# Routing gates of an expert layer: one plain four-byte matmul of 128 columns a token in place of two rounded parts side by side

## The edit

`gate_t` holds the gate itself (F32, one number a token and choice), and the split into two rounded parts goes, with its wait. `hot_i` and `hot_j` become F32; `hot_j` has 128 columns a token, made by one `tensor_scalar` with two per-partition numbers. The matmul has 128 columns of unrounded operands. `gate_tokens` reads the gates where the matmul left them: one copy into `gm` in place of the second sum, and the multiplication takes them straight out of PSUM, so the first sum and the wait behind it go.

```diff
-        gate_t = place("gate_t", [P, T, 2], 2048, F32R)
+        gate_t = place("gate_t", [P, T], 2048)
         HOTS = 2
-        hot_i = place("hot_i", [P, HOTS, P], 4096, F32R)
-        hot_j = place("hot_j", [P, HOTS, 2, P], 4096 + 512 * HOTS, F32R)
+        hot_i = place("hot_i", [P, HOTS, P], 4096)
+        hot_j = place("hot_j", [P, HOTS, P], 4096 + 512 * HOTS)
...
-            V.tensor_copy(gate_t[:, :, 0], ps[:, 6, 0:T]).then_inc(gate_split, 1)
-            dve.wait_ge(gate_split, 1)
-            V.tensor_tensor(gate_t[:, :, 1], ps[:, 6, 0:T], gate_t[:, :, 0].bitcast(F32),
-                            ALU.subtract).then_inc(routed, 1)
+            V.tensor_copy(gate_t[:], ps[:, 6, 0:T]).then_inc(routed, 1)
...
-                    ins = V.scalar_tensor_tensor(
-                        out=hot_j[:, n], in0=iota_ps.unsqueeze(1).to_broadcast([P, 2, P]),
-                        scalar=j_t[:, t:t + 1],
-                        in1=gate_t[:, t, :].bitcast(F32).unsqueeze(2).to_broadcast([P, 2, P]),
-                        op0=ALU.is_equal, op1=ALU.mult)
+                    ins = V.tensor_scalar(hot_j[:, n], iota_ps, j_t[:, t:t + 1], gate_t[:, t:t + 1],
+                                          ALU.is_equal, ALU.mult)
...
-                parts = ps[:, 4 + m % 2, :].rearrange("p (t a j) -> p t a j", t=HOTS, j=P)
-                both = parts.rearrange("p t a j -> p t j a")
-                sums = ps[:, 7, P:(1 + HOTS) * P].rearrange("p (t j) -> p t j", j=P)
+                gates = ps[:, 4 + m % 2, 0:HOTS * P].rearrange("p (t j) -> p t j", j=P)
                 if m:
                     dve.wait_ge(gated_done, m)
-                chain.inc(V.tensor_reduce(sums[:, :, 0:j], both[:, :, 0:j], AX.X, ALU.add))
                 v = gm[:, j:NKEY, tokens_of(m)].rearrange("p j t -> p t j")
-                V.tensor_reduce(v, both[:, :, j:NKEY], AX.X, ALU.add)
-                chain.wait()
+                chain.inc(V.tensor_copy(v, gates[:, :, j:NKEY]))
                 v = gm[:, 0:j, tokens_of(m)].rearrange("p j t -> p t j")
-                V.tensor_tensor(v, sums[:, :, 0:j], v, ALU.mult).then_inc(gated_done, 1)
+                V.tensor_tensor(v, gates[:, :, 0:j], v, ALU.mult).then_inc(gated_done, 1)
...
-                    ins = plain(ps[:, 4 + half, 2 * n * P:2 * (n + 1) * P], hot_i[:, n, :],
-                                hot_j[:, n].rearrange("p a j -> p (a j)"), True, True)
+                    ins = plain(ps[:, 4 + half, n * P:(n + 1) * P], hot_i[:, n, :], hot_j[:, n, :],
+                                True, True)
```

More of the change, by code:

```diff
@@ L251, in build @@
         act_gated = sem("act_gated")
-        gate_split = sem("gate_split")
         gated_done, hh_done, hl_done = sem("gated_done"), sem("hh_done"), sem("hl_done")
```

## The program it belongs to

```python
def peer_ffn(xn, w_query, sub_keys, expert_down, expert_up):
    ...
    best_s, best_pos = lax.top_k(cand_s, PEER_TOPK)
    idx = jnp.take_along_axis(cand_i, best_pos, axis=-1)
    gates = jax.nn.softmax(best_s, axis=-1)
    ...
        u = expert_down[ib]
        act = jax.nn.gelu(jnp.einsum('tkd,td->tk', u, xb).astype(f32))
        vv = expert_up[ib]
        return jnp.einsum('tk,tkd->td', (gb * act).astype(vv.dtype), vv)
```

## The kernel as it stood

| what | value |
|---|---|
| median of 3 runs | 3045.9 us (3045.24 to 3046.08) |
| span of the profiled execution | 3043.0 us |
| TensorE (PE) busy | 3032.5 us, 15688 instructions |
| GpSimd (POOL) busy | 2540.3 us, 1980 instructions |
| ScalarE (ACT) busy | 1675.6 us, 2518 instructions |
| VectorE (DVE) busy | 1671.8 us, 2847 instructions |
| moved by DMA | 659.90 MB, mean 217 GB/s |

### Profiler output for the unedited kernel

The page is one execution under the profiler, slowest core; times in us unless marked ns, Lnnn a source line. Parts: engine busy times, 40 slices in busy tenths (PEclk is TensorE's granted clock), DMA queues, the critical chain, the costliest instruction groups (busy, mean ns, idle before and its releaser), DMA issues.

```text
span 3043.0 us, 48568 instructions
## 1 busy us (share of the span) xinstructions
PE 3032.5 (100%) x15688; PEld 2580.9 (85%) x15688; DVE 1671.8 (55%) x2847; ACT 1675.6 (55%) x2518; POOL 2540.3 (83%) x1980
## 2 busy tenths in 40 slices
PE   9999999999999999999999999999999999999999
PEld 8888888888888888788888888888888888888887
DVE  5478244444310033655732357167782269999899
ACT  5754544444444455544444444477774467777776
POOL 7888989999999999897788889988889988865554
PEclk9999999999999999999999999999999999999999
DMA  6554655555565565454445655555555589999997
GB/s 243 172 183 156 194 180 190 189 188 191 187 207 194 193 203 175 162 191 159 146 165 193 201 186 193 193 180 182 178 178 194 193 308 369 361 363 339 363 370 261
DMA packets 189529, 659.90 MB, mean 217 GB/s; under 512 B 22976, under 2 KB 28224, under 8 KB 189024
## 3 DMA queue, kind: packets, MB, share of 16 engines
q1 hardware_dynamic: 159168, 573.64, 54.1%
q0 software_dynamic: 20480, 67.15, 6.0%
q10 hardware_dynamic: 9760, 17.60, 1.8%
HBM read 649.92 MB, written 8.39 MB: 216 GB/s over the span
## 4 chain that ended last, share of the span: by engine, by line
PE 96%; DVE 1%; POOL 1%; issue 1%; DMA 1%; ACT 1%; SPq 0%; DVEq 0%; POOLq 0%; ACTq 0%
PE ps L2438 32%; PE ps L2442 16%; PE ps L2534 8%; PE ps L2541 8%; PE ps L2536 8%; PE ps L3082 3%; PE ps L3078 3%; PE ps L3083 3%; PE ps L3080 3%; PE ps L3079 3%; PE ps L2599 3%; POOL lo L621 1%; PE ps L2594 0%; PE ps L2660 0%; DMA raw<-in_stream 0%
## 5 line engine op out<-in xcount | busy, mean ns | idle before, releaser
L621 POOL TENSOR_TENSOR lo<-raw,hi 128x512 fp32r<-128x512 f32 x1656 | 2160.8, 1316 | 290.4 <-PE ps L2442 97.3
L2438 PE MATMUL ps<-xx,hi 128*128 128x512 f32 x4288 | 1425.6, 395 | 0.6 <-DVE xx L1353 0.2
L689 ACT ACTIVATE hi<-raw 128x1024 fp32r<-128x1024 f32 x826 | 871.3, 1060 | 874.4 <-PE ps L2442 417.8
L2442 PE MATMUL ps<-xx,lo 128*128 128x256 f32 x4288 | 1018.9, 279 | 0.0
L2442 PEld LDWEIGHTS ps<-xx,lo 128*128 128x128 f32 x4288 | 807.7, 188 | 96.6 <-POOL lo L621 0.6
L2438 PEld LDWEIGHTS ps<-xx,hi 128*128 128x128 f32 x4288 | 727.9, 188 | 89.6 <-DVE xx L1353 2.1
L2534 PE MATMUL ps<-hi,xx 128*128 128x512 f32 x608 | 240.9, 396 | 0.1
L2536 PE MATMUL ps<-hi,xx 128*128 128x512 f32 x608 | 237.0, 390 | 0.0
L3078 PE MATMUL ps<-hi,hg 128*128 128x512 f32 x504 | 196.3, 390 | 1.2 <-ACT hi L1309 1.2
L3079 PE MATMUL ps<-hi,hg 128*128 128x512 f32 x504 | 196.1, 389 | 0.0
L3080 PE MATMUL ps<-hi,hg 128*128 128x512 f32 x504 | 196.1, 389 | 0.0
(11 more groups left out here) (399 smaller groups left out, 4488.7 us busy)
## 6 DMA issues: line engine op xcount, KB each, us to landing
raw<-in_stream SPq DMA_DIRECT2D x955, 512.0 KB, 3.3
raw_up<-in_stream SPq DMA_DIRECT2D x128, 512.0 KB, 6.5
side_acts<-side ACTq DMA_DIRECT2D x32, 128.0 KB, 2.2
wg<-in_w_gates ACTq DMA_DIRECT2D x1, 2048.0 KB, 8.5
bias<-in_rpb ACTq DMA_DIRECT2D x8, 256.0 KB, 3.5
gbc<-in_gains ACTq DMA_DIRECT2D x2, 1024.0 KB, 5.4
spill<-hx ACTq DMA_DIRECT2D x4, 512.0 KB, 4.1
row<-in_stream,row_up POOLq DMA_INDIRECT x128, 7.8
```

The lines of the kernel that those rows point to most:

```text
L621: nc.gpsimd.tensor_tensor(lo[:, k % 2, n], raw[:, k, n], hi[:, k, n].bitcast(F32), ALU.subtract)\
L689: nc.scalar.activation(hi[:, k, :], raw[:, k, :], ACT.Copy).then_inc(hi_done, 1)
L2438: M.matmul(ps[:, b_, :], w_h, xx[:, i_].rearrange("p a t -> p (a t)"), start=first, stop=False)
L2442: return M.matmul(t_bank(b_), w_l, xh[:, i_, :], start=False, stop=last)
```

## A guess before measuring

TensorE, never idle in the gate stretch, was taken as the bound. The profiled span of 3043.0 us plus 20.4 for the gate matmuls made 3063.4, and 2.9 from span to median made 3066.3 us, range 3063.6 to 3070.5.

## Timing with the edit

Run time went up by 0.63%.

The changed kernel took a median of 3065.14 us (3064.11 to 3066.72, 4 runs) against 3045.99 us before (3045.24 to 3050.64, 4 runs): +19.2 us, ratio 1.0063 with a 95% interval of 1.0051 to 1.0076. The forecast was 3066.3, range 3063.6 to 3070.5. The profiled execution took 3064.11 us, its span 3062.3 us, 19.3 us longer than the span before.

A forecast was written before the change was run, and what follows sets the result against it.

The forecast's parts named there:

- The bound: Gate stretch, 1987 to 2281 us: TensorE has no idle time, so a change in a pair goes straight to the end.
- The term of the sum: Gate matmuls: 96 pairs go from 0.2335 to 0.446 us each, +20.4 us, all on the path.
- The isolated records: Gate pair: four plain records alone between rounded matmuls, which no row showed; taken at 0.446 us a pair.
- the keys' value: Key-score calls of the same shape and types: 0.2231 us a call, 0.446 us a pair, taken for the gate matmuls.
- Rival A: Gate matmuls: plain records overlap, 0.249 us a pair, 3047.4 us, from 64-partition records of 0.062 us; chance 0.04.
- rival B: Gate pairs: fixed 0.20 us for turning back to rounded operands, seen after a 64-partition group; +19.2 us, 3085.5; chance 0.04.
- B's last sentence: Weight loads: fast load off for F32 would mean slower loads; trace shows no difference, 186 to 193 against 187 to 192 ns.
- Rival C: Gate call stays one rounded pass, now of 128 columns, saving half of 0.117 us: -11.2 us, 3034.7; chance 0.02.
- VectorE's saving: VectorE's one-hots and reading of the gates: some 70 to 110 us less work, costing or giving the end nothing.
- The cover: A pair's one-hots are ready 1.35 us before TensorE wants them, growing to about 1.5, so VectorE's change stays hidden.

## Afterwards

### Why the prediction was right, point by point

- **The bound.** Right: TensorE had no idle time in the stretch before or after, and the pair's length went to the end one for one. VectorE's shorter reading alone moved the time by 0.01 us.
- **The term of the sum.** A pair was priced at 0.446 - 0.2335 = 0.2125 us and measured 0.215; 96 of them 20.4 and 20.6 us. The price came from rows of the same shape, so it held although the text did not say what in a call sets its cost. The runs say it: two loads of four-byte weights at about 0.11 us, with 64 columns as with 128. The Trainium skill, "TensorE: Matmul & The Clock Gate", section "LDWEIGHTS (loading the stationary operand)", prices a load in ns at its columns over 1.2, an estimated 107 ns for 128 columns. The trace nearly agrees, with 112 to 115 ns from load to load (a load's record lasts 187 to 193). The Trainium skill, "TensorE: Matmul & The Clock Gate", section "Back-to-back issue gap", which the prediction weighed, would with its 81 ns a matmul have given an estimated +39.7 us. That is not borne out: the change cost 19.2 us, and a call took 0.22 us, not 0.324.
- **The isolated records.** The open question, four plain records between rounded matmuls, came out at the keys' value of 0.446: 0.44 and 0.45 us in the chain, with 0.46 and 0.47 us for the wide matmuls behind them. Issuing them twice showed that no turnaround hides in it.
- **Rival A** (plain passes cheap) and **rival B** (turnaround) were both read from the same 64-partition group. A fell with the result, 0.11 us a record, and its ground was not the 64 partitions alone, at which a record cost as much. B fell with the run that issues each matmul twice; the run over half the partitions shows that a change of partitions costs as much as the excess behind that group. The loads that B's last sentence compares are four bytes wide on both sides, so they could show no difference; two-byte loads took 96 to 100 ns for their 186 to 193.
- **Rival C's price** was wrong: a rounded call of 128 columns was put at half of 0.117 us; it measured no gain at all. Had the type not changed, the time would have stayed at 3046, not gone to 3035.
- **VectorE's saving** was put at 70 to 110 us and is 52. Mainly two terms were mis-sized. The one-hots, "nearer half, since elements halve", at 0.26 us, measured 0.404 (0.477 before). And the copy that replaces the second sum costs as much as the sum did:

```profile
L2271 DVE COPY gm<-ps x96: 290/398/487, 1993.8 to 2298.9; 128x158 f32<-128x158 f32 x2, 128x156 f32<-128x156 f32 x2, 128x154 f32<-128x154 f32 x2, 128x152 f32<-128x152 f32 x2
```

The copy's median is 398 ns, against 390. Only the first sum's 43 us went as forecast, and the multiplication, which the prediction left as it was, rose from a median of 486 to 530 ns. None of it lay on the path.
- **The cover** was named wrongly. The prediction measured it at the one-hots, 1.35 us. The multiplication ends later and TensorE waits for it too. The timeline of the kernel before, the piece that signals `gated_done`:

```profile
2133.59 0.47 DVE L2284 TENSOR_TENSOR gm<-ps,gm 128x142 f32<-128x142 f32 x1
```

It ends at 2134.06 us for the pair at 2134.36: 0.30 us of cover, not 1.35. In the same half of a block the change raised it to 2138.21 - 2137.12 = 1.09 us. The misreading cost nothing only because the change shortened VectorE's series, which is luck as far as this point goes. An edit that had lengthened it by 0.3 us would probably have been felt: on the changed kernel two copies of some 0.9 us, less than its 1.09, already were. On the kernel before it was not tried.

### What to carry to other kernels

Where TensorE never waits, price a matmul by the nearest rows of the same types, shape and partitions, and count its loads before its columns: with four-byte weights, cutting columns from 256 to 128 (rounded) or from 128 to 64 (plain) gave nothing, and going from rounded to plain doubled the loads. An engine's cover is not its idle share. It is the time between the end of the one series of its pieces that a step of the bound engine needs, and that step; find the last semaphore in it.

### What was not expected of the hardware

- A plain F32 call is two records, each with its own load: 0.112 us a record at 128 columns and the same beat at 64, 0.215 us at 256. A rounded call of 128 columns takes no less of the beat than one of 256, 0.117 us.
- Matmuls over 64 partitions between matmuls over 128 cost 0.2 us on the way in and 0.2 us on the way out: 3103.86 us against 3065.14, for half the multiplications. All from one half of the partitions, they start 0.11 us apart; in the linear attention, with the two halves by turns, 32 of them took 1.99 us.
- Two-byte loads take 96 to 100 ns and four-byte ones 186 to 193, but the two-byte pair gained only 0.045 us of the 0.12 its columns promised (3.9 us in all).
- On VectorE, a comparison and product with two per-partition numbers took 0.404 us over 128 columns, where the form with one number and a second tensor took 0.477 us over 256; a copy out of PSUM of half the elements was no faster than the sum over all of them (398 and 390 ns).
